# Twelve gate tiles moved from the S5 blocks to the delta-rule heads

**Trace summary.** One profiled execution on the slowest core, in us unless ns is written; L12 is line 12 of the kernel. 1 busy time (PEld: TensorE's weight loads), 2 busy tenths in 40 slices (PEclk: granted clock), 3 DMA queues, 4 the chain that ended last, 5 costly groups with the idle time before them and its releaser, 6 DMA issues. The chain is left out here.

```text
span 3176.6 us, 54020 instructions
## 1 busy us (share of the span) xinstructions
PE 2787.0 (88%) x22278; PEld 1847.8 (58%) x22481; DVE 1504.6 (47%) x2080; ACT 1100.5 (35%) x1840; POOL 1274.0 (40%) x1413
## 2 busy tenths in 40 slices
PE   5666989998988987989998995998879999999996
PEld 2234656665666675557766763454447657756754
DVE  5234655555555553757677664442273313321322
ACT  4122443442443442244544445211353203311322
POOL 1133433434432430166576540233386326514621
PEclk8777988988889888989999998999979999999998
DMA  7511111112121213233334337152001111111111
GB/s 282 182 55 56 41 63 65 46 61 73 39 68 29 76 45 112 76 78 83 80 89 133 81 77 255 35 176 76 22 27 54 47 34 54 41 47 46 42 41 66
DMA packets 244582, 242.21 MB, mean 76 GB/s; under 512 B 26285, under 2 KB 216286, under 8 KB 241014
## 3 DMA queue, kind: packets, MB, share of 16 engines
q1 hardware_dynamic: 231238, 207.32, 21.4%
q10 hardware_dynamic: 11520, 21.01, 1.8%
q0 software_dynamic: 1584, 10.49, 0.8%
HBM read 191.12 MB, written 43.45 MB: 74 GB/s over the span
## 5 line engine op out<-in xcount | busy, mean ns | idle before, releaser
L171 POOL TENSOR_TENSOR w_pair<-w_raw,w_pair 128x1024 bf16<-128x1024 f32 (+1 forms) x112 | 255.5, 2282 | 889.4 <-ACT w_pair L166 887.6
L1055 PE MATMUL bank<-hn,w_pair 128*128 128x512 bf16 (+1 forms) x2241 | 482.5, 370 | 33.8 <-POOL w_pair L171 15.1
L182 PE MATMUL t_bank<-ys,w_pair 128*128 128x512 bf16 (+1 forms) x2114 | 393.8, 345 | 10.8 <-PEq L2497 8.4
L1055 PEld LDWEIGHTS bank<-hn,w_pair 128*128 128x128 bf16 x2304 | 237.6, 104 | 232.8 <-issue 77.7
L2846 PE MATMUL t_bank<-hn,w_pair 128*128 128x320 bf16 x2112 | 301.7, 305 | 32.3 <-DVE hn L3091 31.9
L2192 PE MATMUL s_banks<-hn,w_pair 128*128 128x512 bf16 (+1 forms) x1677 | 315.3, 344 | 7.6 <-PEq L1753 4.9
L182 PEld LDWEIGHTS t_bank<-ys,w_pair 128*128 128x128 bf16 x2160 | 212.5, 98 | 187.5 <-issue 13.4
L2846 PEld LDWEIGHTS t_bank<-hn,w_pair 128*128 128x128 bf16 x2112 | 209.3, 100 | 121.2 <-DVE hn L3091 25.1
L2192 PEld LDWEIGHTS s_banks<-hn,w_pair 128*128 128x128 bf16 x1728 | 169.5, 98 | 142.6 <-POOL w_pair L171 5.3
L166 ACT ACTIVATE w_pair<-w_raw 128x1024 bf16<-128x1024 f32 (+1 forms) x112 | 116.5, 1041 | 389.2 <-PE t_bank L182 254.2
L182 PE MATMUL b_out<-ys,w_pair 128*128 128x512 bf16 (+1 forms) x1129 | 214.3, 350 | 41.1 <-DVE ys L2592 30.1
(11 more groups left out here) (452 smaller groups left out, 5360.5 us busy)
## 6 DMA issues: line engine op xcount, KB each, us to landing
w_raw<-in_w_in SPq DMA_DIRECT2D x56, 512.0 KB, 4.1
w_ada_rows<-in_w_ada SPq DMA_DIRECT2D x24, 1024.0 KB, 5.7
w_raw<-in_w_gu SPq DMA_DIRECT2D x44, 512.0 KB, 4.4
hn<-scratch_g SPq DMA_DIRECT2D x24, 640.0 KB, 5.6
scratch_g<-gate_ring ACTq DMA_DIRECT2D x48, 256.0 KB, 2.2
mat<-scratch_cum SPq DMA_DIRECT2D x16, 640.0 KB, 4.9
at<-scratch_cum SPq DMA_DIRECT2D x16, 640.0 KB, 5.0
qg<-scratch_cum SPq DMA_DIRECT2D x16, 640.0 KB, 7.9
```

The lines of the kernel that those rows point to most:

```text
L171: pool.tensor_tensor(K.w_pair[:, slot, 1, 0:kt, :], K.w_raw[:, slot, 0:kt, :], K.w_pair[:, slot, 0, 0:kt, :], ALU.subtract).then_inc(K.w_l ...
L182: mm = pe.matmul(out[:, c0:c0 + cn], K.w_pair[:, slot, w, k, :], x[:, a, k, c0:c0 + cn], start=i < 3, stop=i >= 9 * kt - 3)
L1055: mm = pe.matmul(bank[:, 6 + n % 2, 0:cn], K.w_pair[:, slot, w, k, :], K.hn[:, a, k, c0:c0 + cn], start=i == 0, stop=i == 23)
```

**Old kernel.**

- median of three runs: 3178.48 us
- the profiled execution's own time: 3178.34 us
- its span: 3176.6 us
- TensorE busy / mean granted clock: 2787.0 us (88%) / 0.919
- VectorE, ScalarE, GpSimd busy: 1504.6, 1100.5, 1274.0 us

**Computes.**

```python
proj = h @ w_in[l].astype(f32)
qkv, z, b_raw, a_raw, u, gate_a, gate_b = jnp.split(proj, [cut1, cut2, cut3, cut4, cut5, cut6], axis=-1)
...
o_f, s_f = gated_delta_chunked(q, k, v, beta[:, :, 0], g[:, :, 0], s0[:, 0])
o_b, s_b = gated_delta_chunked(rev(q), rev(k), rev(v), rev(beta[:, :, 1]), rev(g[:, :, 1]), s0[:, 1])
o = rmsnorm(o_f + rev(o_b), dn_norm[l]) * jax.nn.silu(z.reshape(bsz, n_tok, H_A, DV))
y_a = o.reshape(bsz, n_tok, H_A * DV) @ w_br_a[l].astype(f32)
...
y_b = y_s @ w_br_b[l].astype(f32)
merged = jax.nn.sigmoid(gate_a) * y_a + jax.nn.sigmoid(gate_b) * y_b
out = merged @ w_out[l].astype(f32)
```

**Patch.** Twelve of the sixteen gate tiles become tiles `G` of the heads: one under each scan of heads 0 to 5, two under that of head 6, three under that of head 7 and one behind it. They are stored without sigmoid. Four gate tiles and the eight of the first branch stay in the S5 blocks, whose gaps go from 48 to 24 slots. The branches apply the sigmoid to the six stored pairs on ScalarE. Loads and splits of the heads' weights are put in the new order of tiles.

```diff
+GATES_UNDER = {h: 1 for h in range(H - 2)} | {H - 2: 2, H - 1: 4}
+HEAD_GATES = sum(GATES_UNDER.values())
+GATE_J0 = HEAD_GATES // 2
+def head_tiles(h):
+    gates = [("G", sum(GATES_UNDER.get(x, 0) for x in range(h)) + i) for i in range(GATES_UNDER.get(h, 0))]
+    under = [t for t in (("V", h + 1), ("K", h + 2)) if 0 <= t[1] < H] + gates[:3]
+    return under, [t for t in (("Z", h + 1), ("Q", h + 2)) if 0 <= t[1] < H] + gates[3:]
...
+                def gate_out(h, t, c):
+                    c0, cn = CHUNKS[c]
+                    dst = zs[:, (h + 1) % 2, c0:c0 + cn]
+                    if t[1]:
+                        act.wait_ge(s.g_store[c], 16 * t[1])
+                    chunk(t, c, dst, ACT.Copy)
+                    act.wait_ge(s.chunk_read, 3 * TILE[t] + c + 1)
+                    act.dma_start(K.scratch_g[gate_row(t[1])][:, c0:c0 + cn], dst).then_inc(s.g_store[c], 16)
...
-                            work.setdefault(at_round(3 * j + c), []).append((copy_raw, t, c))
-                        follow = {"V": ("Z", h + 1), "K": ("Q", h + 2)}.get(t[0])
-                        if follow in TILE:
-                            work[at_round(3 * j + 2)].append((high, follow))
+                            do = (gate_out, h, t, c) if t[0] == "G" else (copy_raw, t, c)
+                            work.setdefault(at_round(3 * j + c), []).append(do)
+                        if h < 0 or j < 2:
+                            work[at_round(3 * j + 2)].append((high_after, t))
...
-        K.q += 3 * KT // 2
-        NT = 3 * KT
-        GATES = 2 * KT
-        GAP = 48
+        GATES = 2 * KT - HEAD_GATES
+        NT = KT + GATES
+        K.q += NT // 2
+        GAP = 24
...
+                def gates(j):
+                    act.wait_ge(s_parts[j % 2], 48 * (j // 2 + 1))
+                    act.activation(parts(j)[:, 0, :], parts(j)[:, 0, :], ACT.Sigmoid).then_inc(s_sa, 1)
+                    act.activation(parts(j)[:, 2, :], parts(j)[:, 2, :], ACT.Sigmoid).then_inc(s_sb, 1)
+
+                gates(0)
                 for j in range(KT):
                     split_high(K, act, q1 + j // 2 + 1, j % 2)
                     act.wait_ge(s_mg, j + 1)
                     act.activation(ys[:, 0, j, :], parts(j)[:, 0, :], ACT.Copy).then_inc(s_mhi, 1)
+                    if j + 1 < GATE_J0:
+                        gates(j + 1)
```

More of the change, by code:

```diff
@@ L207, in sources @@
         "u": (lambda j, slot: cols(w["w_in"], j, 2 * P, U0 + slot * P), KT),
-        "gates": (lambda j, slot: cols(w["w_in"], j, P, GB0 if slot else GA0), KT),
+        "gates": (lambda j, slot: cols(w["w_in"], j, P, (GB0 if slot else GA0) + GATE_J0 * P), KT),
         "branch_a": (lambda j, slot: cols(w["w_br_a"], j, 2 * P, slot * P), KT),
@@ L745 @@
 HALVES = ((0, 5), (5, 5))
-TILES = [("K", 0)] + [t for n in range(H) for t in (("Q", n), ("V", n), ("K", n + 1), ("Z", n)) if t[1] < H]
+GATES_UNDER = {h: 1 for h in range(H - 2)} | {H - 2: 2, H - 1: 4}
[5 more added lines that the diff above has]
+    return under, [t for t in (("Z", h + 1), ("Q", h + 2)) if 0 <= t[1] < H] + gates[3:]
+TILES = [t for h in range(-2, H) for part in head_tiles(h) for t in part]
 TILE = {t: i for i, t in enumerate(TILES)}
-CONVS = [t for t in TILES if t[0] != "Z"]
+CONVS = [t for t in TILES if t[0] not in "ZG"]
 CONV = {t: i for i, t in enumerate(CONVS)}
@@ L898, in phase_heads @@
         s.s_store = K.sem("h_s_store")
+        s.g_store = [K.sem(f"h_gate_stored_{c}") for c in range(3)]
         q0 = K.q
-        K.q += 2 * H
+        K.q += len(TILES) // 2
         SEG = ((0, NS, 0), (NS, NP_, NS + CONV_W - 1))
@@ L910, in phase_heads @@
         is_head = lambda n: 0 <= n < H
-        tiles_under_scan = lambda h: [t for t in (("V", h + 1), ("K", h + 2)) if is_head(t[1])]
-        tiles_between = lambda h: [t for t in (("Z", h + 1), ("Q", h + 2)) if is_head(t[1])]
+        tiles_under_scan = lambda h: head_tiles(h)[0]
+        tiles_between = lambda h: head_tiles(h)[1]
+        gate_row = lambda i: KT * (i % 2) + i // 2
+        u_q = q0 + len(TILES) // 2
         STRETCH = 9
@@ L922, in weights @@
                 def weights(t):
-                    load_tile(K, sync, *pair(TILE[t]), K.i["w_in"][0][:, bass.ds(t[1] * P + TILE_COL[t[0]], P)])
+                    c0 = t[1] // 2 * P + (GB0 if t[1] % 2 else GA0) if t[0] == "G" else t[1] * P + TILE_COL[t[0]]
+                    load_tile(K, sync, *pair(TILE[t]), K.i["w_in"][0][:, bass.ds(c0, P)])
                 def decay_row(d, n):
@@ L932, in _ @@
                     n, m = h + 1, h + 2
[L933 to L937, removed]
+                    for t in tiles_under_scan(n)[:1]:
+                        weights(t)
                     if h >= 0:
@@ L950, in _ @@
                             sync.dma_start(K.o["new_state_delta"][0, 0, d, h], state[:, 2 + d, :]).then_inc(s.s_store, 16)
+                    for t in tiles_under_scan(n)[1:2]:
+                        weights(t)
                     if is_head(m):
@@ L959, in _ @@
                         sync.dma_start(K.scratch_o[h], opair[:, :, :]).then_inc(s.o_store, 16)
-                    for t in (("Z", n + 1), ("Q", n + 2)):
-                        if is_head(t[1]):
-                            weights(t)
+                    for t in tiles_under_scan(n)[2:] + tiles_between(n):
+                        weights(t)
+                    if n == LAST:
+                        load_pair(K, sync, u_q, "u", 0)
+                for c in range(3):
+                    sync.wait_ge(s.g_store[c], 16 * HEAD_GATES)
                 sync.wait_ge(s.o_store, 16 * H)
@@ L1028, in _ @@
                         decays_at(n)
+                        if is_head(m):
+                            low(("Q", m))
                         scaled_q(n)
@@ L1031, in _ @@
                         decays_mat(m)
-                    if is_head(n + 1):
-                        low(("V", n + 1))
+                    under, rest = tiles_under_scan(n), [t for t in tiles_between(n) if t[0] != "Q"]
+                    for t in under[:1]:
+                        low(t)
                     if is_head(m):
[L1035 to L1038, removed]
+                        inverse(m, {2: under[1:2], 14: under[2:] + rest})
+                    elif n == LAST:
+                        for t in under[1:] + rest:
+                            low(t)
+                        low_pair(K, pool, u_q, "u")
             @block.tensor
@@ L1284, in _, with high_place, high_after @@
             def _(act):
-                def high(t):
-                    split_high(K, act, *pair(TILE[t]))
+                def high_place(i):
+                    split_high(K, act, *pair(i))
+                def high_after(t):
+                    high_place(TILE[t] + 2)
                 def chunk(t, c, out, func):
@@ L1328, in z_gate @@
                     c0, cn = CHUNKS[c]
+                    stored = sum(GATES_UNDER.get(x, 0) for x in range(t[1]))
+                    if stored:
+                        act.wait_ge(s.g_store[c], 16 * stored)
                     chunk(t, c, zs[:, t[1] % 2, c0:c0 + cn], ACT.Copy)
@@ L1411, in _ @@
                 act.wait_ge(s.consts, 16)
-                high(("K", 0))
+                high_place(0)
+                high_place(1)
                 for h in heads:
@@ L1423, in _ @@
                         level1(h, "V")
+                    if h >= 0:
+                        high_after(tiles_under_scan(h)[2])
                     if is_head(m):
@@ L1446, in _ @@
                         act.activation(ff[:, :], ss[:, 1, :], ACT.Exp, scale=-0.5).then_inc(s.o_exp, 1)
+                    if h == LAST:
+                        for t in tiles_between(h):
+                            gate_out(h, t, 0)
+                            gate_out(h, t, 1)
                     if is_head(n):
@@ L1457, in _ @@
                         z_gate(("Z", n), 2)
[L1458 to L1462, removed]
+                    if is_head(n):
+                        high_after(("Z", n))
                     if is_head(n):
@@ L1480, in _ @@
                         copy_raw(("Q", n + 1), 2)
-                    if is_head(m + 1):
-                        high(("K", m + 1))
+                    if is_head(m):
+                        high_after(("Q", m))
+                    if h == LAST:
+                        for t in tiles_between(h):
+                            gate_out(h, t, 2)
+                            high_after(t)
                     if is_head(m):
@@ L1515, in under_scan @@
                             taps.setdefault(1 + w if h >= 0 else 0, []).append((("Q", h + 1), w))
-                    for j, t in enumerate(x for x in tiles_under_scan(h) if x[0] != "Z"):
+                    for j, t in enumerate(x for x in tiles_under_scan(h) if x[0] != "G"):
                         first = 2 * (chunk_gap(h, 3 * j + 2) // 3 + 1) if h >= 0 else 0
@@ L2293, in store_chunks @@
                             act.wait_ge(s.chunk_read, 2 * t + c + 1)
```

(7 more changed lines are left out.)

**Estimate beforehand.** The prediction took TensorE as the S5 blocks' limit before, and VectorE's chain and its hand-overs with half the filling. Sum: 3178 - 95 (S5 blocks) + 51 (heads) = 3134 us, range 3085 to 3180 us.

**After the run.** Change in run time: +1.8%.

The changed kernel takes 3236.12 us (median of four runs, 3232.56 to 3246.89), the kernel before 3179.41 us in the same comparison: ratio 1.0176, 95% interval 1.0158 to 1.0195. The profiled execution's span is 3235.3 us, 58.7 us more than before.

What follows compares the result with a forecast made beforehand.

Steps and rivals of the forecast that it cites:

- 95 us back from the S5 blocks: S5 blocks: of VectorE's 137.7 us waiting for chunk inputs, about 95 us come back when twelve tiles leave.
- 51 us added to the heads: Heads: 24 us for the first six, about 10 for the seventh and 17 for the last, 51 us longer.
- the sign: Whole kernel: the change makes it faster, chance 0.74; within 0.2% 0.07, slower 0.19.
- VectorE waits 137.7 us for chunk inputs from TensorE: S5 blocks before: VectorE's 137.7 us wait; about 95 us return, the rest stays as chunk inputs queue behind kernel rows.
- the strongest case for a slower kernel: Third tiles fill nothing, heads gain 157 us; S5 clock drops, only 100 us return: 3235 us; slower had chance 0.19.
- 4 us a tile: First six heads: each third tile of 13.1 us lengthens its head by 4 us, 24 us in all.
- 5 us of idle filled: Heads: of a third tile's 13.1 us, 5 us fill TensorE's idle time in the scan's unfilled last rounds.
- 4 us of clock regained: Heads: of a third tile's 13.1 us, 4 us return because filled rounds avoid the slow clock after the scan.
- For the seventh I charged 10 us: Seventh head: its two tiles cost about 10 us.
- for the last 17 us: Last head: its four tiles, in a head whose scan had no tile, cost about 17 us.
- the 22 us of idle and the clock of 0.80 in the last stretch: Last stretch of the heads before the change: TensorE idle 22 us at mean clock 0.80.
- I charged nothing: Branches: sigmoids of twelve rows join ScalarE, a pair per 13.1 us tile of TensorE, at no added time.

**Why the prediction was wrong.**

I forecast 3134 us: 95 us back from the S5 blocks, 51 us added to the heads. Measured were 40 us back and 87 us added. Both terms failed, the sign with them. The main cause of the slower kernel: twelve tiles were taken from a stage whose next limit lay only 3 us a block below the one that they set, and were put where TensorE had little idle time to fill. Most of the 87 us in the heads are the moved matmuls themselves: with 66 of 72 matmuls of each moved tile left out, the stretch from the first scan to the S5 blocks took 1035.9 us, against 1114.1 us changed and 1027.5 us before (78 us in that trace, its kernel's fastest execution; some 75 us by the ratios over all executions).

**The 95 us from the S5 blocks.** In an S5 block TensorE makes the chunk inputs that VectorE scans, then from the scans the outputs, then the kernel rows of the next block; the tiles' matmuls in the gaps between are the filling. The forecast had said that with half the filling VectorE's chain and its hand-overs would set the pace, but it never added that chain up. The step that failed was: VectorE waits 137.7 us for chunk inputs from TensorE, so with half the filling most of that wait comes back. The wait fell to 101.0 us. I had read a wait of one engine on another as queueing behind the filling. Most of it is order: VectorE's two scans (15.6 us in one block, followed through the trace) end before TensorE's outputs can start, and outputs, last filling, kernel rows and the next chunk inputs (14.2 us) end before VectorE can scan again. VectorE does tables meanwhile and waits for the rest. That chain is 29.8 us long in that block; a block went from 33.3 us on average (TensorE's limit) to 30.2 us. With 66 of 72 matmuls of every remaining tile left out of the blocks they still took 29.7 us, so a floor that is not TensorE's filling is shown. That VectorE was busy 348 of 500 us before told nothing of it: the floor is the sum of parts of two engines that follow each other.

The two longest blocks, 35.9 us each, have another limit that the forecast didn't see. There a tile's last matmuls stood behind the outputs, so GpSimd had to wait up to 17.1 us to split the next weights before it could begin its tables; ScalarE waited 14.6 us for the tables, and TensorE's kernel rows 7.0 us for ScalarE. With the last gap's filling issued one gap earlier, which also brings that split forward, the two blocks took 25.5 and 27.4 us and all S5 blocks 493.2 instead of 523.0 us.

**The clock in the S5 blocks.** I named it only in the strongest case for a slower kernel. It is real: the mean granted clock of the S5 blocks went from 0.96 to 0.89, and after an idle of 4.85 us the outputs began at 0.74 us a pair with a granted clock of 0.50, the lower of its two levels, against 0.44 us at 0.98. Issuing some of the filling twice ahead of the outputs, so that TensorE idled less there, brought the clock to 0.92 and shortened the blocks by 15 us (11 us against another trace of the same blocks), with 20 us more work. The Trainium skill says in "TensorE: Matmul & The Clock Gate", section "Part 1: The HAM clock gate", that the slow clock is the default and activity releases the full one; by that rule less filling slows what remains, and the trace agrees (0.74 us a pair at 0.50, 0.44 us at 0.98).

**The heads.** For the first six I charged 4 us a tile, from 5 us of idle filled and 4 us of clock regained; they cost 5.3 us each (31.8 us). In four of them the mean clock rose from 0.89 or 0.90 to 0.95 and a tile cost between nothing and 4.6 us, 2.2 us on average; in the second and third it went from 0.88 to 0.90 and stayed at 0.89, and they cost 7.5 and 15.6 us. These two are no scatter: in three other kernels with the same heads they took 133.9 to 134.0 us and 138.4 to 139.7 us, here 133.8 and 139.5. So the tile was cheap where it kept the clock up, which I had counted on everywhere. In the third, TensorE stood still for 5.26 us right behind the scan, for nothing that the profile shows, and the 20 us from there ran at 0.74:

```profile
688.57 0.51 PE L1109 MATMUL bank<-inv_l,mat_d 32*32 32x16 f32 x20 [5.26 <-issue]
```

What held it up, and so why two heads didn't keep the clock, was not tried.

For the seventh I charged 10 us and it cost 16.5; for the last 17 us, and it cost 40.4. There I had counted the 22 us of idle and the clock of 0.80 in the last stretch as there to be filled. But the idle lay behind the scan (5.81 us) and at the change of phase (8.75 us, 9.54 us after the change), not in the scan: a round of the scan without filling lasted 2.81 us with TensorE busy nearly throughout, and 27 matmuls of a gate tile (6.3 us) made it 8.05 us.

**The branches.** I charged nothing; they took 3.1 us more, within the scatter of some 4 us that the S5 blocks show from run to run.

My strongest case for a slower kernel came to 3235 us, close to what was measured, but by another sum: 157 us added and 100 us back, where it was 87 and 40. That the numbers agree is chance.

What stays open: the blocks are uneven, 24.7 to 35.9 us in the changed kernel from the second on. Eight times ScalarE waited for GpSimd's tables, 79.7 us in all, and the kernel rows waited for ScalarE's reading of the outputs seven times, 23.4 us in all; 13.8 us of these are the two long blocks. How much of the average of 30 us that is was not isolated, since no run moved GpSimd's split alone.

**What to carry to other kernels.**

Before work is taken from a full engine, find the next limit: follow one block's hand-overs from engine to engine around to the same point, and add up the durations that must follow each other; a busy share of 70% on the next engine is no floor. Before work is put into "gaps", measure how long the stage takes without any filling (here a scan round of 2.81 us): only what lies between that and TensorE's own work is free. Where filling does hide, put it ahead of the wait rather than behind it, and look at what waits for its end on the other engines: the same matmuls one gap earlier shortened the S5 blocks by 30 us, 19 of them in two blocks where the filling's end had held up GpSimd's tables.

**What the runs showed of the hardware.**

Adding matmuls made a stage shorter: with 216 issued a second time ahead of TensorE's wait for VectorE, the S5 blocks took 508 us instead of 523 us, their granted clock rose from 0.89 to 0.92, and the fp32 products behind the wait fell from a mean of 340 to 305 ns.

A VectorE multiply of two operands in on-chip memory that took 0.86 us at the median of the 32 of its kind took 2.52 us while GpSimd split a weight tile (changed kernel, both engines; the multiply of the same shape right behind it took 0.82 us):

```profile
1578.80 3.04 POOL L171 TENSOR_TENSOR w_pair<-w_raw,w_pair 128x1024 bf16<-128x1024 f32 x1 [0.24 <-issue]
1579.99 2.52 DVE L2483 TENSOR_TENSOR pq<-c_tmp,pos_cos 128x644 f32<-128x644 f32 x1
1582.44 0.82 DVE L2483 TENSOR_TENSOR pq<-c_tmp,pos_sin 128x644 f32<-128x644 f32 x1
```

It ended 0.67 us after the split did. The Trainium skill's page "SBUF — State Buffer", section "SBUF: two separate sides", holds that the two engines' shared port is an exclusive lock and the later one blocks; this row agrees, and the multiply was 1.7 us longer for it, inside the chain of that block.
